# Moving a kernel's on-chip buffers by 32 bytes, and the low parts of its transposed tiles by 832 more

## The chip, the core and the metric

The kernel runs on one core of a Trainium2 chip. The core has a matrix engine (TensorE, PE in the rows, its weight loads PEld), a vector engine (VectorE, DVE), a scalar engine (ScalarE, ACT), GpSimd (POOL) and a queue engine (SyncE, SP), each with its own instruction stream; they meet only at semaphores. All of them work out of one on-chip memory of 128 partitions. Every buffer is a column range that starts at the same byte address in each partition. The metric is the device time of one execution in microseconds (us).

## The reference, cut to what matters

Two transformer blocks over 512 tokens of width 1,024, all in float32:

```
x = x + concat(rms(global_attention(qa, ka, va)), rms(dilated_attention(qb, kb, vb))) @ w_out   # from rms(x) @ w_in
x = x + (gelu(conv(h @ w_up)[gate]) * conv(h @ w_up)[val]) @ w_down                             # h = rms(x)
...
x = x + g1 * concat(ssd_scan(...), windowed_attention(...)) @ w_out_2      # from (rms(x) * (1 + sc1) + sh1) @ w_in_2
x = x + g2 * moe(h2)             # 32 experts, 2 of them per token, each silu(h @ w_gate) * (h @ w_up) @ w_down
return rms(x)
```

The first block's projections (w_in, w_out, w_up, w_down) and the second block's (w_in_2 in three pieces, w_out_2) are plain products of a 512-row activation with a large weight. They are what the change bears on.

## The kernel before, in words

The order of work is written out by hand, one stream per engine. The stages on TensorE are, in time: norm and `w_in` (to 140 us), attention (to 271), `w_out` (to 316), `w_up` with the convolution (323 to 570), `w_down` (576 to 696), the pieces of the second block's input projection, `w_kvd`, `w_zq` and `w_xbc` (707 to 846), the scan woven with windowed attention (to 1013), `w_out2` (to 1058), routing, and the 32 experts (to 1600).

A float32 product in these projections is made of three products in the type fp32r. Each operand is split into a high part (a rounding copy, `hT_high`, `weights_high`) and a low part (what the rounding left, `hT_low`, `weights_low`), and TensorE adds high x high, high x low and low x high into one accumulator. So there are always three matmuls in a row, here called a triple. A matmul has a stationary operand of 128 columns, loaded by a weight load that runs beside the matmul ahead of it, and a moving operand, streamed through. The rows name the moving operand first: `bank<-weights_high,hT_low` streams weights past a stationary `hT_low`.

- In `w_in`, `w_out`, `w_down`, `w_zq`, `w_kvd` and `w_out2` the weights move (512 columns, in the last chunk of `w_in` 256, in `w_kvd` 272), and the activation is stationary.
- In `w_up` and `w_xbc` the activation moves (512 columns), and the weights are stationary.

Where these operands lie: `hT_high` is laid over the buffer `hT`, `weights_high` and `weights_low` over the second and third slot of `ring`. For `w_out`, `w_up`, `w_kvd`, `w_zq`, `w_xbc` and `w_out2` the low part `hT_low` lies in the `arena`, at column `LOW_AT`. For `w_in` the eight rows of the low part are spread: rows 0 to 3 over `hTc` (`hT_low_a`), rows 4 to 6 in the arena at `DIST_AT` (`hT_low_b`), row 7 over `xn` (`hT_low_c`). In `w_down` both parts of the hidden activation lie inside `hT_high` (rows 0 to 3 high, 4 to 7 low), so its rows show `hT_high` for both. A row of `hT_high`, `hT_low` or a weight part is 512 float32 columns, 2,048 bytes, except that weight rows are 1,024 bytes in `w_up` and `w_xbc` and 1,088 in `w_kvd`, and 4,096 where 1,024 weight columns are taken as two halves.

Weights come by DMA into two halves of the first slot of `ring`; ScalarE makes the high part (L963), VectorE the low part (L1788), and TensorE waits for both. The expert stage uses whole float32 operands, read by matmuls without the split: 64 MB of weights for each of gate, up and down are streamed through six slots in `arena` and `ring`.

Of the kernel before, what the change touches and what calls it, by code (L numbers as in the profile page):

```python
# [14 lines left out]
P = 128  # L15
T, CTX, D = 512, 256, 1024
TT, CT = T // P, CTX // P
AT = TT + CT
KT = D // P
# [16 lines left out]
ARENA = 17760  # L36
BIASW = T + (TT - 1) * P
# [121 lines left out]
def two_blocks(nc, consts_d, rope1_d, dist_d, h_d, inp, out):  # L159
    ctx = ExitStack()  # L160
    with ctx:
        cols, _, _ = constants()
        ncols = sum(w for _, w in cols.values())

        def sb(name, shape, dt=F32):
            return ctx.enter_context(nc.sbuf_tensor(name, shape, dt))
# [9 lines left out]
            return v.unsqueeze(len(v.shape)).broadcast_to(list(v.shape) + [n])  # L176


        const = sb("const", [P, ncols])

        def C(name, parts=P):
            a, w = cols[name]
# [4 lines left out]
        hT_at = nc.sbuf_base  # L187
        hT = sb("hT", [P, KT, T])
        hTc_at = nc.sbuf_base
# [21 lines left out]
        arena_at = nc.sbuf_base  # L211
# [3 lines left out]
        LOW_AT = 13312  # L215
        DIST_AT = 14336

        def over(name, shape, column):

            return nc.alloc_sbuf_tensor_at(name, shape, F32R, offset=column)  # L220

        hT_high = over("hT_high", [P, KT, T], hT_at)
        hT_low = over("hT_low", [P, KT, T], arena_at + 4 * LOW_AT)

        low1 = [over("hT_low_a", [P, 4, T], hTc_at), over("hT_low_b", [P, 3, T], arena_at + 4 * DIST_AT),
                over("hT_low_c", [P, 1, T], xn_at + 4 * TT * D)]

        def low_row(name, j):

            return low1[j // 4 + j // 7][:, j % 7 % 4, :] if name == "norm1" else hT_low[:, j, :]  # L230
# [2160 lines left out]
```

## Time and profile before

| | us |
|---|---|
| median of 3 runs | 1617.49 |
| lowest, highest | 1615.98, 1619.42 |
| the profiled execution's own time | 1615.08 |
| its span, first to last instruction | 1613.2 |
| TensorE matmul busy | 1504.9 |
| VectorE busy | 917.4 |
| ScalarE busy | 515.4 |

Matmuls are pipelined, so the duration of one (some 390 ns for 512 columns) is longer than the distance between the starts of two. What a stage costs is read from the distance of the starts. The clock in the profile is the share of TensorE's full speed that was granted: 1.00 is 2.4 GHz, 0.50 is 1.2 GHz.

### The profile page before, as it was taken

How to read it: one execution, taken by the hardware profiler on the slowest of the kernel's cores; microseconds unless marked ns; L12 is line 12 of the kernel's file. 1: busy time of each engine (PE TensorE's matmuls, PEld its weight loads, DVE VectorE, ACT ScalarE, POOL GpSimd, SP SyncE). 2: the span in 40 equal slices, each digit the busy share in tenths (PEclk: the TensorE clock that was granted, in tenths of full speed). 3: DMA queues.
4: the chain of work that ended last, by engine and by line, in shares of the span. 5: the costliest groups of instructions: out<-in, count | busy, mean ns of one | idle time of the engine just before them, and what ended most of it. 6: DMA issues, size and time to landing. Idle time of an engine off the chain costs nothing.

```text
span 1613.2 us, 21217 instructions
## 1 busy us (share of the span) xinstructions
PE 1504.9 (93%) x8183; PEld 1044.9 (65%) x8183; DVE 917.4 (57%) x1701; ACT 515.4 (32%) x938; POOL 99.4 (6%) x132
## 2 busy tenths in 40 slices
PE   7899998999999999999999897988999999999896
PEld 6677666888777778887887686774444443343333
DVE  4845775367777667844665686383454354344435
ACT  4435664343353332242526444321101111010102
POOL 0000000000000000001003123001101000000100
PEclk9999998999999999999999999999999999999999
DMA  7222011155453358703010000564999999999994
GB/s 226 79 79 73 1 47 53 52 171 156 130 144 110 100 180 269 231 27 131 27 53 27 1 1 1 209 259 169 409 401 413 405 405 408 402 408 397 408 413 172
DMA packets 112366, 308.40 MB, mean 191 GB/s; under 512 B 13983, under 2 KB 65535, under 8 KB 90763
## 3 DMA queue, kind: packets, MB, share of 16 engines
q1 hardware_dynamic: 102640, 296.33, 49.3%
q0 software_dynamic: 3200, 7.87, 1.5%
q10 hardware_dynamic: 6427, 2.84, 0.7%
q8 instruction: 67, 1.10, 0.3%
q14 instruction: 32, 0.26, 0.0%
HBM read 306.99 MB, written 4.22 MB: 193 GB/s over the span
## 4 chain that ended last, share of the span: by engine, by line
PE 76%; DVE 9%; DMA 6%; ACT 4%; issue 3%; ACTq 1%; POOL 0%; SPq 0%; DVEq 0%; POOLq 0%
PE bank L1299 70%; PE bank L1302 6%; DMA arena<-in_w_up 5%; ACTq L1029 1%; DVE arena L2167 1%; ACT hT_high L1023 1%; ACT weights_high L963 1%; DVE hTc L2291 1%; ACT xn L1001 1%; DVE ring L2109 0%; DVE hT L2302 0%; DVE xn L1808 0%; DVE x_res L2180 0%; DVE ring L2111 0%; DVE xn L2179 0%
## 5 line engine op out<-in xcount | busy, mean ns | idle before, releaser
L1299 PE MATMUL bank<-weights_high,hT_high 128*128 128x512 f32 (+2 forms) x736 | 256.9, 388 | 13.7 <-ACT arena L1048 4.0
L1299 PE MATMUL bank<-weights_low,hT_high 128*128 128x512 f32 (+2 forms) x560 | 214.3, 383 | 0.0
L1788 DVE TENSOR_TENSOR weights_low<-ring,weights_high 128x2048 fp32r<-128x2048 f32 (+2 forms) x61 | 135.6, 2224 | 137.5 <-ACT weights_high L963 136.6
L963 ACT ACTIVATE weights_high<-ring 128x2048 fp32r<-128x2048 f32 (+2 forms) x61 | 113.4, 1859 | 204.1 <-PE bank L1299 159.2
L1299 PEld LDWEIGHTS bank<-weights_high,hT_high 128*128 128x128 f32 x736 | 140.0, 190 | 42.2 <-issue 7.1
L1299 PE MATMUL bank<-hT_high,weights_high 128*128 128x512 f32 x416 | 164.2, 395 | 0.8 <-DVE hT_low L1826 0.8
L1299 PE MATMUL bank<-hT_low,weights_high 128*128 128x512 f32 x416 | 163.1, 392 | 0.0
L1299 PE MATMUL bank<-hT_high,weights_low 128*128 128x512 f32 x416 | 161.8, 389 | 0.0
L2291 DVE TENSOR_TENSOR hTc<-bank,mod_gain 128x512 f32<-128x512 f32 x32 | 22.1, 692 | 193.7 <-PE bank L1302 193.7
L1299 PE MATMUL bank<-arena,hTc 128*64 128x512 f32 x496 | 115.4, 601 | 8.4 <-DMA arena<-in_w_up 6.7
L1299 PE MATMUL bank<-ring,hTc 128*64 128x512 f32 (+1 forms) x544 | 121.1, 583 | 0.0
L1299 PEld LDWEIGHTS bank<-weights_low,hT_high 128*128 128x128 f32 x560 | 106.8, 191 | 20.4 <-issue 0.2
L1299 PEld LDWEIGHTS bank<-hT_high,weights_high 128*128 128x128 f32 x416 | 78.2, 188 | 21.2 <-issue 3.4
L1266 ACT ACTIVATE hTc<-bank 128x512 f32<-128x512 f32 x32 | 19.1, 597 | 221.1 <-PE bank L1299 221.1
L1299 PEld LDWEIGHTS bank<-hT_high,weights_low 128*128 128x128 f32 x416 | 78.1, 188 | 17.3
L1299 PEld LDWEIGHTS bank<-hT_low,weights_high 128*128 128x128 f32 x416 | 78.1, 188 | 16.4
L1299 PEld LDWEIGHTS bank<-arena,hTc 128*64 128x64 f32 x496 | 38.1, 138 | 77.7 <-issue 77.6
L1299 PEld LDWEIGHTS bank<-ring,hTc 128*64 128x64 f32 (+1 forms) x544 | 41.5, 140 | 71.0 <-issue 69.8
L1299 PE MATMUL bank<-ring,hT 128*64 128x512 f32 x256 | 68.6, 686 | 18.4 <-DVE hT L2302 18.4
L1299 PE MATMUL bank<-weights_high,hT_low 128*128 128x512 f32 (+1 forms) x224 | 85.5, 382 | 0.0
L1302 PEld LDWEIGHTS bank<-const,xn 64*128 64x128 f32 (+1 forms) x464 | 56.5, 198 | 42.5 <-issue 38.6
L1125 ACT ACTIVATE arena<-bank,convw 128x512 f32<-128x512 f32 x44 | 34.2, 778 | 148.4 <-PE bank L1299 148.4
(326 smaller groups left out, 2452.7 us busy)
## 6 DMA issues: line engine op xcount, KB each, us to landing
arena<-in_w_up SPq DMA_DIRECT2D x32, 1024.0 KB, 19.7
arena<-in_w_down SPq DMA_DIRECT2D x16, 2048.0 KB, 21.9
ring<-in_w_gate SPq DMA_DIRECT2D x32, 1024.0 KB, 16.9
ring<-in_w_up SPq DMA_DIRECT2D x32, 1024.0 KB, 19.0
ring<-in_w_down SPq DMA_DIRECT2D x16, 2048.0 KB, 20.4
arena<-in_w_gate SPq DMA_DIRECT2D x30, 1024.0 KB, 17.8
xn<-in_w_ada SPq DMA_DIRECT2D x48, 512.0 KB, 4.5
ring<-in_w_up SPq DMA_DIRECT2D x44, 512.0 KB, 5.1
```

The source lines that it names most:

```text
L963: high_ready.tick(s.activation(part_view(w_high, key), raw_view(key), ACT.Copy), k)
L1001: squared.tick(s.activation(junk[:, a:b], src(t)[:, a:b], ACT.Square, accum_out=sums[:, t * n + i:t * n + i + 1]), (name, t, a))
L1023: hT_act.tick(s.activation(dst, bank[:, 0:dst.shape[1]], ACT.Identity, scale=sc, bias=sh), k)
L1029: act.dma_start(dst, src).then_inc(more_in, 16)
L1125: tap_mid.tick(s.activation((conv_g, conv_v)[gv][:, f % 2, :], bank[:, :], ACT.Identity, scale=convw[:, 44 + ch:45 + ch], bias=convw[:, 13 ...
L1266: s.activation(gu[:, par, :], ps[1][:, :], ACT.Copy).then_inc(gu_ready, 1)
L1299: return nc.tensor.matmul(o, lhsT, rhs, start=start, stop=stop)
L1302: return nc.tensor.transpose(o, i, ident[0:n, 0:n])
L1788: low_ready.tick(v.tensor_tensor(part_view(w_low, key), raw_view(key), part_view(w_high, key), ALU.subtract), k)
L2167: ins = v.tensor_scalar(decay[:, i % 3, g * 4 + h, :], bank[:, h * P:(h + 1) * P], sm[:, 7, a:a + 1], 0.0, ALU.subtract, ALU.min)
L2291: v.tensor_tensor(xT[:, par, :, :], ps[0][:, :].rearrange("p (j n) -> p j n", j=KT), wide(mod_gain[:, 2, :], BLK), ALU.mult).then_inc(xt_s ...
```

## The change

Buffers are placed one behind the other, each rounded up to 32 bytes. `const` was 7,896 bytes long, and what follows it started at 32 modulo 64. It is now padded to a multiple of 16 columns, 7,936 bytes, so that everything behind it lies 32 bytes further on. And the low parts in the arena, `hT_low` and `hT_low_b`, move by a computed `LINED_UP` of 208 columns (832 bytes) more. The high parts then lie a whole number of 2,048 bytes away.

```
-        const = sb("const", [P, ncols])
+        const = sb("const", [P, -(-ncols // 16) * 16])
...
-        hT_low = over("hT_low", [P, KT, T], arena_at + 4 * LOW_AT)
-
-        low1 = [over("hT_low_a", [P, 4, T], hTc_at), over("hT_low_b", [P, 3, T], arena_at + 4 * DIST_AT),
+        LINED_UP = (hT_at - arena_at - 4 * LOW_AT) % (4 * T) // 4
+        hT_low = over("hT_low", [P, KT, T], arena_at + 4 * (LOW_AT + LINED_UP))
+
+        low1 = [over("hT_low_a", [P, 4, T], hTc_at), over("hT_low_b", [P, 3, T], arena_at + 4 * (DIST_AT + LINED_UP)),
                 over("hT_low_c", [P, 1, T], xn_at + 4 * TT * D)]
+
+        assert LOW_AT + LINED_UP + KT * T <= ARENA and LINED_UP + 3 * T <= 2 * BIASW
```

Start addresses in bytes, worked out from the shapes in the program:

| buffer | before | mod 64 | mod 2,048 | after | mod 64 | mod 2,048 |
|---|---|---|---|---|---|---|
| `hT_high` | 40,800 | 32 | 1,888 | 40,832 | 0 | 1,920 |
| `hT_low_a` | 57,184 | 32 | 1,888 | 57,216 | 0 | 1,920 |
| `hT_low_c` | 81,760 | 32 | 1,888 | 81,792 | 0 | 1,920 |
| `ring` | 89,952 | 32 | 1,888 | 89,984 | 0 | 1,920 |
| `weights_high` | 106,336 | 32 | 1,888 | 106,368 | 0 | 1,920 |
| `weights_low` | 122,720 | 32 | 1,888 | 122,752 | 0 | 1,920 |
| `gates` | 140,992 | 0 | 1,728 | 141,024 | 32 | 1,760 |
| `arena` | 152,608 | 32 | 1,056 | 152,640 | 0 | 1,088 |
| `hT_low` | 205,856 | 32 | 1,056 | 206,720 | 0 | 1,920 |
| `hT_low_b` | 209,952 | 32 | 1,056 | 210,816 | 0 | 1,920 |

Some small vectors and `gates` go the other way, from 0 to 32 modulo 64. No instruction is added, taken out or moved on any engine, and no wait and no DMA differs but in its addresses.

## Rows read from the trace of the kernel before

**Rows 1.** The page: busy time of TensorE; the chain that ended last, by engine.

```profile
PE 1504.9 (93%) x8183; PEld 1044.9 (65%) x8183; DVE 917.4 (57%) x1701; ACT 515.4 (32%) x938; POOL 99.4 (6%) x132
...
PE 76%; DVE 9%; DMA 6%; ACT 4%; issue 3%; ACTq 1%; POOL 0%; SPq 0%; DVEq 0%; POOLq 0%
```

**Rows 2.** Busy time by stage: w_in, w_out, w_up, w_down, experts.

```profile
core 0: us, PE busy (x) PEld busy (x) DVE busy (x) ACT busy (x) POOL busy (x), PEclk, DMA share, GB/s
18.70:140.00 121.30, 113.25 (x564) 94.53 (x564) 67.31 (x131) 46.73 (x92) 0.00 (x0) 0.97 0.31 95
271.00:316.00 45.00, 44.57 (x194) 36.32 (x195) 13.62 (x16) 11.60 (x17) 0.00 (x0) 1.00 0.17 47
323.00:570.00 247.00, 246.80 (x1075) 198.91 (x1076) 173.53 (x204) 95.95 (x104) 0.00 (x0) 1.00 0.47 138
576.00:696.00 120.00, 119.63 (x528) 99.10 (x529) 86.99 (x96) 37.05 (x36) 0.00 (x0) 1.00 0.61 202
1150.00:1600.00 450.00, 424.73 (x2192) 184.07 (x2188) 192.52 (x314) 48.21 (x89) 36.06 (x53) 0.97 0.98 393
```

**Rows 3.** Matmul groups by form: count | busy us, mean ns.

```profile
L1299 PE MATMUL bank<-weights_high,hT_high 128*128 128x512 f32 x672 | 237.4, 395 | 10.0 <-DVE hT_low_a L1826 3.5 <-ACT arena L1048 2.8 <-DVE hT_low L1826 2.6
...
L1299 PE MATMUL bank<-hT_high,weights_high 128*128 128x512 f32 x416 | 164.2, 395 | 0.8 <-DVE hT_low L1826 0.8
...
L1299 PE MATMUL bank<-weights_high,hT_low 128*128 128x512 f32 x192 | 75.6, 394 | 0.0
...
L1299 PE MATMUL bank<-weights_high,hT_low_b 128*128 128x512 f32 x48 | 19.0, 395 | 0.0
...
L1299 PE MATMUL bank<-weights_high,hT_high 128*128 128x256 f32 x32 | 9.3, 290 | 1.2 <-ACT arena L1048 1.2
```

**Rows 4.** Timeline, w_down: first and last of 20 such rows, start first.

```profile
599.84 0.39 PE L1299 MATMUL bank<-weights_low,hT_high 128*128 128x512 f32 x1
...
612.76 0.39 PE L1299 MATMUL bank<-weights_low,hT_high 128*128 128x512 f32 x1
```

**Rows 5.** Timeline, w_zq: first and last of 18 such rows.

```profile
740.14 0.39 PE L1299 MATMUL bank<-weights_high,hT_low 128*128 128x512 f32 x1
...
751.93 0.39 PE L1299 MATMUL bank<-weights_high,hT_low 128*128 128x512 f32 x1
```

**Rows 6.** Timeline, w_up: first and last of 18 such rows.

```profile
361.27 0.39 PE L1299 MATMUL bank<-hT_low,weights_high 128*128 128x512 f32 x1
...
372.95 0.39 PE L1299 MATMUL bank<-hT_low,weights_high 128*128 128x512 f32 x1
```

**Rows 7.** Timeline, 256-column chunk of w_in: 7 triples apart, then 12 apart.

```profile
131.02 0.28 PE L1299 MATMUL bank<-weights_high,hT_low_a 128*128 128x256 f32 x1
...
133.54 0.28 PE L1299 MATMUL bank<-weights_high,hT_low_a 128*128 128x256 f32 x1
...
134.33 0.28 PE L1299 MATMUL bank<-weights_high,hT_low_b 128*128 128x256 f32 x1
...
138.59 0.28 PE L1299 MATMUL bank<-weights_high,hT_low_b 128*128 128x256 f32 x1
```

**Rows 8.** Timeline, w_xbc: whole float32 operands, 16 records of 256 columns.

```profile
792.24 3.62 PE L1299 MATMUL bank<-hTc,ring 128*128 128x256 f32 x16
```

**Rows 9.** Busy time in the first 2.8 us of w_in, columns as in Rows 2.

```profile
19.00:21.80 2.80, 2.80 (x7) 2.12 (x7) 2.80 (x4) 1.49 (x1) 0.00 (x0) 0.50 0.98 347
```

**Rows 10.** Timeline of that window: two matmuls that are three apart.

```profile
19.67 0.63 PE L1299 MATMUL bank<-weights_high,hT_low_a 128*128 128x512 f32 x1
...
20.95 0.63 PE L1299 MATMUL bank<-weights_high,hT_low_a 128*128 128x512 f32 x1
```

**Rows 11.** One VectorE operation with x_res, and with gates: ns min/median/max.

```profile
L2003 DVE TENSOR_TENSOR x_res<-bank,x_res x8: 681/692/692, 688.0 to 696.4; 128x512 f32<-128x512 f32 x8
...
L2179 DVE TENSOR_TENSOR xn<-bank,gates x8: 691/692/692, 1048.5 to 1058.2; 128x512 f32<-128x512 f32 x8
```

**Rows 12.** What TensorE waited for in w_in: us in total, times, longest.

```profile
PE bank L1302 <- DVE arena L1893: 4.0, 2, 2.6
PE bank L1299 <- ACT arena L1048: 4.0, 3, 1.8
```

## The prediction

> **What bounds the kernel now.** I read the page's shares first, then busy time by stage, then the timeline inside the stages. The chain that ended last is TensorE for 76% of the span [rows 1], and in w_out, w_up and w_down TensorE is busy for 99% of the stretch or more, while VectorE reaches 173.5 of 247.0 us at most and the DMA share stays at or under 0.61 [rows 2]. In these stages the distance between two matmul starts is the time of the kernel. The experts are different: there the DMA share is 0.98 for 450 us [rows 2]. That stage starts on TensorE's work and lasts as long as its weights take, so what is won ahead of it should move it forward whole.
>
> So the question is what sets the distance. I take three starts at a time, since each output is made of triples. In w_down 19 triples take 612.76 − 599.84 = 12.92 us, 680.0 ns each [rows 4]. In w_zq 17 take 11.79 us, 693.5 ns [rows 5]. In w_up 17 take 11.68 us, 687.1 ns [rows 6]. The reader is to see two things.
>
> First, all of these are longer than the array needs: 512 columns at 2.4 GHz are 213.3 ns, a triple 640. Matmuls of whole float32 operands, which take two cycles a column, come much nearer: 16 of 256 columns take 3.62 us; with the last one's 0.38 us of length taken off, 15 distances are 216 ns for the same 512 cycles [rows 8]. They want half as many bytes per cycle. And at a granted clock of 0.50 [rows 9] three fp32r matmuls are 1.28 us apart, 427 ns each, which is 512 columns at 1.2 GHz and nothing more [rows 10]. What is lost appears only where a column is wanted every 0.42 ns: it lies in reading, not in the array.
>
> Second, the triples differ by nearly equal steps: 680.0, 687.1, 693.5. A step of 6.67 ns is 16 columns at 2.4 GHz, 64 bytes of float32. 680.0 is 102 steps, 686.7 is 103, 693.3 is 104. The 256-column chunk fits as well: with `hT_low_a` 2.52 us over 7 triples is 360 ns, 54 steps [rows 7]. I read a step as the reading of one 64-byte line. A row of 2,048 bytes has 32 lines, but from a start at 32 modulo 64, as all operands here have, it touches 33. w_down's matmul takes 34 steps: 33 lines and one more.
>
> **The change, part by part.** Nothing is added or removed, so the sum is made of distances.
>
> The low parts. w_down, where all operands lie at one address modulo 2,048, costs 102 steps a triple, and w_zq, with the same form of matmul but `hT_low` at 1,056 against 1,888, costs 104 [rows 4, 5]. w_out and w_out2 have the operands and order of w_zq. I take it that equal offsets make these 102. In w_up, where `hT_low` is the moving operand, no row shows equal offsets: between 103 steps kept and 102 I take 102, the value of the only stage that has equal offsets. Counts: 192 triples in w_out, w_zq and w_out2, 416 in w_up and w_xbc, 48 in w_in [rows 3]. Gain: 192 × 13.5 ns = 2.6 us, 416 × 7.1 = 3.0, 48 × 13.5 = 0.6; 6.2 us, or 3.2 with the other bound for w_up.
>
> In the Trainium skill, "SBUF — State Buffer", section "Who interferes with whom", says that PE never waits on anyone and that contention comes from one shared port pair alone. By it neither offset would matter and the sum would be nought. Rows 4 and 5 disagree: one form, one clock, 680.0 against 693.5 ns.
>
> The 64 bytes. No fp32r operand here starts at 0 modulo 64, so the trace doesn't show an aligned one. Bounds: nothing gained (34 steps stay), or all down to the 216 ns of rows 8, where reading is no limit. Between them lies one line less, 33 steps, 220.0 ns, 660 a triple. I take 33: the line that is touched twice goes, and I see no reason why the other step should. For a triple of 256 columns that is 51 steps, 340 ns.
>
> Sum with 660 a triple: w_up and w_xbc 416 × 27.1 ns = 11.3 us; w_down 176 × 20.0 = 3.5 (the 672 rows of high by high are 128 of w_in, 192 of the three w_zq-like stages, and two for each of w_down's 176 triples [rows 3]); w_out, w_zq and w_out2 192 × 33.5 = 6.4; w_in's 512-column triples 80 × 20.0 + 48 × 33.5 = 3.2, its 32 of 256 columns × 20 = 0.6; w_kvd, 32 triples of 272 columns, no row, by one step for each matmul 32 × 20 = 0.6. Together 25.6 us. Of w_in's 3.8 I take back half: TensorE waits there 8.0 us for ScalarE and VectorE [rows 12], whose chains don't get shorter, so a faster matmul partly waits longer. Elsewhere the two engines have room: the highest load is w_up's, 173.5 us of VectorE in a stage that falls from 247 to about 237 [rows 2]. Net 23.7 us.
>
> The other engines. `gates` starts at 0 modulo 64 before, `x_res` at 32, and one VectorE operation of one shape takes a median of 692 ns with either [rows 11]. I cost VectorE and ScalarE at nothing; the buffers that go from 0 to 32 (`gates`, small vectors) for the same reason too. For the DMAs no row separates destinations by alignment. Bounds: nothing, or one 32-byte piece in each 8 KB row of weights, 1 in 256 of the 450 us, 1.8 us, either way. I take nothing.
>
> **How this stands to the runs.** The sum is against the profiled execution, 1613.2 us of span and 1615.1 in all, 2.4 under the median of 1617.5. I take 23.7 from the median: **1594 us**.
>
> **The rivals.**
>
> 1. *Both extra steps go* (216 ns): another 12 ns for each of 416 + 176 + 192 + 128 = 912 triples of 512 columns, 10.9 us, so 1583. For it: float32 matmuls reach 216 at 32 modulo 64 [rows 8]; in the 256-column chunk the triples around `hT_low_b` (three of four) take 4.26/12 = 355 ns where 360 is usual [rows 7], so the second step is not always paid. Against: w_down pays it with equal offsets, every time. In the Trainium skill, "TensorE: Matmul & The Clock Gate", section "Back-to-back issue gap", gives columns / 2.4 + 2.5 ns at the full clock, 215.8 ns for 512 columns. Rows 4 to 6 all lie above it; rows 8 agree.
>
> 2. *Alignment does nothing*, only the offset counts: 6.2 us, 1611 (1614 if w_up keeps 103 steps). For it: the steps could be TensorE's own rhythm and not lines. Against: a row would then be 32 lines, and two steps of each matmul have no cause. In the Trainium skill, "Advanced Engine Details and Errata", section "SBUF Cachelines", gives lines of 16 bytes, on which a start at 32 sits as well as one at 64; by it this rival holds, and no row here shows steps of 16 bytes.
>
> 3. *Slower: the streams collide in step.* With equal offsets and whole lines, the stationary load and the moving stream of each matmul would meet on the same line places, and a matmul pays 35 steps, 233.3 ns, 700 a triple. For it: in the 256-column chunk, unequal offsets were the faster ones [rows 7]. Against: w_down, equal everywhere, is the fastest of the 512-column stages. Price: 416 × 12.9 + 176 × 20 + 192 × 6.5 + 80 × 20 + 48 × 6.5 ns = 5.4 + 3.5 + 1.2 + 1.9 = 12 us, so 1629.5. It decides once a triple costs more than about 687 ns, today's mean over these 912 triples.
>
> 4. *Nothing moves at the end*: the offsets' difference is due to something else in w_zq, or the expert stage gives the gain back because its DMAs wait for something that doesn't move. 1617. Against: its loads wait for slots that TensorE frees, and TensorE's start of that stage depends on all stages ahead. The skill's rule that PE never waits would end here too; rows 4 and 5 speak against it.
>
> **How the numbers follow.** Forecast 0.42, rival 1 0.20, rival 2 0.20, rival 3 0.10, rival 4 0.08. The likeliest case's own range is 1589 to 1599 (w_in's waits, a DMA share of 1.8 us either way). The first three cases hold 0.82; the range from 1579 (rival 1 with w_in's gain kept) to 1613 (rival 2) takes in them and little else. A measurement of this kernel can tell 0.2%, 3.2 us, from no change. Faster: the first three less a small part of rival 2, 0.81; same: that part and rival 4, 0.09; slower: rival 3, 0.10.
>
> **What would show it.** In the changed profile: w_down's triples at 660 ns (rival 1: 648; rival 2: 680); w_zq's and w_up's the same as w_down's; float32 pairs still at 216; VectorE's 692 ns still there; the expert stage as long as now, but starting some 24 us earlier. Wrong would be the forecast if w_down keeps 680, if w_up stays apart from w_down, or if the experts' 450 us grow.

## The result and the profile after

| | before, us | after, us |
|---|---|---|
| median of 20 runs each, on the same chip | 1617.18 | 1612.32 |
| lowest, highest | 1613.57, 1624.03 | 1609.38, 1621.11 |
| span of the profiled execution | 1613.2 | 1610.4 |

The ratio is 0.9968, with a 95% interval from 0.9958 to 0.9978: 5.2 us faster, between 3.6 and 6.8. The forecast was 23.7 us. What came is the second rival, where the alignment does nothing and only the offset of the low parts counts (6.2 us).

The page of the kernel after, busy time and chain by engine, answers to [rows 1]. TensorE is busy for 93% of the span and leads the chain as before, with 2.3 us less of matmul time:

```profile
PE 1502.6 (93%) x8183; PEld 1044.8 (65%) x8183; DVE 916.8 (57%) x1701; ACT 515.8 (32%) x938; POOL 99.3 (6%) x132
...
PE 75%; DVE 8%; DMA 8%; ACT 4%; issue 3%; ACTq 1%; SPq 0%; POOL 0%; DVEq 0%; POOLq 0%
```

The timeline of the kernel after, first and last of the same runs of triples as in [rows 4 to 7], in order of time: the `hT_low_b` part of the 256-column chunk (12 triples apart), w_up (17 apart), w_down (19 apart), w_zq (17 apart).

```profile
134.48 0.28 PE L1302 MATMUL bank<-weights_high,hT_low_b 128*128 128x256 f32 x1
...
138.80 0.28 PE L1302 MATMUL bank<-weights_high,hT_low_b 128*128 128x256 f32 x1
...
360.99 0.39 PE L1302 MATMUL bank<-hT_low,weights_high 128*128 128x512 f32 x1
...
372.55 0.39 PE L1302 MATMUL bank<-hT_low,weights_high 128*128 128x512 f32 x1
...
599.68 0.39 PE L1302 MATMUL bank<-weights_low,hT_high 128*128 128x512 f32 x1
...
612.60 0.39 PE L1302 MATMUL bank<-weights_low,hT_high 128*128 128x512 f32 x1
...
739.82 0.39 PE L1302 MATMUL bank<-weights_high,hT_low 128*128 128x512 f32 x1
...
751.38 0.39 PE L1302 MATMUL bank<-weights_high,hT_low 128*128 128x512 f32 x1
```

w_up takes 11.56 / 17 = 680.0 ns a triple (687.1 before), w_zq 680.0 (693.5 before), w_down 12.92 / 19 = 680.0, exactly as before. All 512-column triples now have w_down's pace, and w_down, where the change moves every operand by 32 bytes and no operand against another, gained nothing. The 256-column chunk got slower with `hT_low_b`: 4.32 / 12 = 360 ns, 355 before.

To see what that is worth by stage, here is the group of matmuls with `hT_low` in each stage: duration of one (min/median/max), then its first and its last start. Before, for w_out, w_up, w_zq, w_xbc and w_out2:

```profile
L1299 PE MATMUL bank<-weights_high,hT_low x64: 389/392/403, 272.0 to 315.6; 128*128 128x512 f32 x64
L1299 PE MATMUL bank<-hT_low,weights_high x352: 388/392/394, 323.5 to 569.3; 128*128 128x512 f32 x176
L1299 PE MATMUL bank<-weights_high,hT_low x64: 390/390/396, 733.2 to 776.9; 128*128 128x512 f32 x64
...
L1299 PE MATMUL bank<-hT_low,weights_high x64: 387/392/394, 778.0 to 845.4; 128*128 128x512 f32 x64
...
L1299 PE MATMUL bank<-weights_high,hT_low x64: 389/396/403, 1014.1 to 1057.7; 128*128 128x512 f32 x64
```

The same groups after:

```profile
L1302 PE MATMUL bank<-weights_high,hT_low x64: 389/389/393, 272.2 to 315.0; 128*128 128x512 f32 x64
L1302 PE MATMUL bank<-hT_low,weights_high x352: 389/389/393, 322.9 to 566.4; 128*128 128x512 f32 x176
L1302 PE MATMUL bank<-weights_high,hT_low x64: 389/389/398, 730.3 to 773.1; 128*128 128x512 f32 x64
...
L1302 PE MATMUL bank<-hT_low,weights_high x64: 389/389/395, 774.3 to 841.4; 128*128 128x512 f32 x64
...
L1302 PE MATMUL bank<-weights_high,hT_low x64: 389/389/397, 1010.9 to 1053.7; 128*128 128x512 f32 x64
```

From first to last start, w_out goes from 43.6 to 42.8 us, w_up from 245.8 to 243.5, w_zq from 43.7 to 42.8, w_xbc from 67.4 to 67.1, w_out2 from 43.6 to 42.8: 5.1 us together, close to the measured 5.2. The starts also show where gains get lost in these two executions. w_out begins 0.2 us later, so nothing of a gain in w_in shows. w_xbc ends 4.0 us earlier, but w_out2 begins only 3.2 earlier: the scan gives back 0.8 us. There the granted clock was 1.00 from 800 to 930 us and 0.96 from 930 to 1010 before, 0.98 and 0.98 after; that this is the reason is not shown. At the end of w_out2 the execution is 4.0 us ahead and at its end 2.8. One execution of each kernel doesn't show how much the experts keep; the ratio above, over 20 runs each, is the better measure.

VectorE's two operations, of [rows 11], after:

```profile
L2006 DVE TENSOR_TENSOR x_res<-bank,x_res x8: 681/692/692, 685.1 to 693.5; 128x512 f32<-128x512 f32 x8
...
L2182 DVE TENSOR_TENSOR xn<-bank,gates x8: 691/692/692, 1044.7 to 1054.2; 128x512 f32<-128x512 f32 x8
```

692 ns still, with `x_res` now at 0 modulo 64 and `gates` at 32, and 2.9 and about 3.9 us earlier.

### The profile page after: what moved, and what is told of

Its sections match the earlier page's. It is cut to its first block, busy times and chain, and to the rows that moved or that the text cites. A ratio compares the mean times of both kernels' runs of the same rounds, so it can differ in the third digit from the quotient of the medians.

```text
span 1610.4 us, 21217 instructions
## 1 busy us (share of the span) xinstructions
PE 1502.6 (93%) x8183; PEld 1044.8 (65%) x8183; DVE 916.8 (57%) x1701; ACT 515.8 (32%) x938; POOL 99.3 (6%) x132
## 2 busy tenths in 40 slices
DMA packets 112367, 308.40 MB, mean 192 GB/s; under 512 B 13984, under 2 KB 65536, under 8 KB 90764
## 4 chain that ended last, share of the span: by engine, by line
PE 75%; DVE 8%; DMA 8%; ACT 4%; issue 3%; ACTq 1%; SPq 0%; POOL 0%; DVEq 0%; POOLq 0%
PE bank L1302 69%; DMA arena<-in_w_up 7%; PE bank L1305 6%; ACTq L1032 1%; DVE arena L2170 1%; ACT hT_high L1026 1%; ACT weights_high L966 1%; DMA ring<-in_w_in 1%; DVE hTc L2294 1%; DVE ring L2112 0%; DVE x_res L2183 0%; DVE ring L2114 0%; DVE hT L2305 0%; DVE xn L2182 0%; SPq L765 0%
## 5 line engine op out<-in xcount | busy, mean ns | idle before, releaser
L1302 PE MATMUL bank<-weights_low,hT_high 128*128 128x512 f32 (+2 forms) x560 | 213.3, 381 | 0.0
L1302 PE MATMUL bank<-arena,hTc 128*64 128x512 f32 x496 | 118.9, 616 | 6.3 <-DMA arena<-in_w_up 4.7
L1305 PE MATMUL bank<-const,arena 128*128 128x128 f32 x429 | 67.9, 282 | 14.7 <-ACT arena L1085 4.9
```

Of the source, the lines that this page charges most:

```text
L1302: return nc.tensor.matmul(o, lhsT, rhs, start=start, stop=stop)
L1305: return nc.tensor.transpose(o, i, ident[0:n, 0:n])
```

## The experiments

### The change in two halves

The first kernel has the padding alone:

```
-        const = sb("const", [P, ncols])
+        const = sb("const", [P, -(-ncols // 16) * 16])
```

> Only const is padded: every buffer starts at 0 modulo 64, the low parts in the arena stay 832 bytes off. Theory 1 (only the equal offset counts, the start modulo 64 does nothing): the time of before within 0.2%; triples 693 ns in w_zq, 687 in w_up, 680 in w_down, as before. Rival (the start modulo 64 gives a part of the gain, or is needed for it): faster by 0.1 to 0.3%, and triples of w_zq or w_up below 693 and 687.

Measured: 1620.17 us (12 runs) against 1617.79 of the kernel before, ratio 1.0002 [0.9985, 1.0019]. (The ratio is an estimate over all runs; the quotient of the two medians is 1.0015, inside the interval.) Its timeline, first and last of 18 rows in w_up and in w_zq, with all operands of these matmuls now at 0 modulo 64:

```profile
361.11 0.39 PE L1299 MATMUL bank<-hT_low,weights_high 128*128 128x512 f32 x1
...
372.78 0.39 PE L1299 MATMUL bank<-hT_low,weights_high 128*128 128x512 f32 x1
...
739.85 0.39 PE L1299 MATMUL bank<-weights_high,hT_low 128*128 128x512 f32 x1
...
751.63 0.39 PE L1299 MATMUL bank<-weights_high,hT_low 128*128 128x512 f32 x1
```

686.5 and 692.9 ns a triple, the paces of before. The interval alone would leave room for 2 or 3 us either way, but the paces don't: the 64-byte start is worth nothing in them.

The second kernel has the move of the low parts alone, so that these operands still start at 32 modulo 64:

```
-        hT_low = over("hT_low", [P, KT, T], arena_at + 4 * LOW_AT)
+        LINED_UP = (hT_at - arena_at - 4 * LOW_AT) % (4 * T) // 4
+        hT_low = over("hT_low", [P, KT, T], arena_at + 4 * (LOW_AT + LINED_UP))
...
-        low1 = [over("hT_low_a", [P, 4, T], hTc_at), over("hT_low_b", [P, 3, T], arena_at + 4 * DIST_AT),
+        low1 = [over("hT_low_a", [P, 4, T], hTc_at), over("hT_low_b", [P, 3, T], arena_at + 4 * (DIST_AT + LINED_UP)),
```

> Only the low parts move by 832 bytes; every buffer still starts at 32 modulo 64. Theory 1: the whole gain, ratio to before about 0.997, triples of 680 ns in every stage. Rival (0 modulo 64 is needed as well): less than two thirds of the gain, and triples above 680 in w_zq or w_up.

Measured: 1613.28 us against 1617.79, ratio 0.9971 [0.9955, 0.9988]. Its w_zq, first and last of 18 rows:

```profile
740.13 0.39 PE L1302 MATMUL bank<-weights_high,hT_low 128*128 128x512 f32 x1
...
751.69 0.39 PE L1302 MATMUL bank<-weights_high,hT_low 128*128 128x512 f32 x1
```

11.56 / 17 = 680.0 ns. This half alone gives the whole gain.

### Which offset counts

To measure the offset by itself, a small kernel runs series of 32 matmuls in fp32r, one series per source line, with nothing beside them:

```
for k in range(32):
    r = k % 8                       # row of 2,048 bytes
    matmul(bank, stationary at row r + s bytes, moving at row r + m bytes)
```

> Twenty series of 32 fp32r matmuls each, nothing else running, instead of the two blocks (the output is not the reference's). Moving and stationary operands at chosen offsets. Theory 1 (the two steps above 32 are no lines touched twice): series a (both at 0) and b (both at 32) alike, 226.7 ns from start to start; 256 columns 120 ns in k and l. Theory of the forecast (33 lines for 32): a 220, b 226.7. Rival (the steps come from the weight load meeting the moving stream): 64 or 32 stationary columns (n, o) or another offset of the stationary operand (c, e to j, p) bring 220 or 216 ns.

Its timeline; each row is one series of 32 (start, us from the first start to the last end). The lines are, with moving offset and stationary offset in bytes: L74 (0, 0), L75 (32, 32), L76 (0, 32), L77 (32, 0), L78 (0, 64), L79 (0, 128), L81 (0, 512), L82 (0, 1024), L89 (0, 1216). The distance of two matmuls is the distance between the starts of two neighbouring series, divided by 32.

```profile
17.70 10.47 PE L74 MATMUL bank<-parts 128*128 128x512 f32 x32 [17.70 <-ACT parts L65]
28.01 7.44 PE L75 MATMUL bank<-parts 128*128 128x512 f32 x32
35.29 7.63 PE L76 MATMUL bank<-parts 128*128 128x512 f32 x32
42.76 7.63 PE L77 MATMUL bank<-parts 128*128 128x512 f32 x32
50.23 7.62 PE L78 MATMUL bank<-parts 128*128 128x512 f32 x32
57.69 7.61 PE L79 MATMUL bank<-parts 128*128 128x512 f32 x32
...
72.44 7.42 PE L81 MATMUL bank<-parts 128*128 128x512 f32 x32
79.69 7.42 PE L82 MATMUL bank<-parts 128*128 128x512 f32 x32
...
120.28 7.50 PE L89 MATMUL bank<-parts 128*128 128x512 f32 x32
127.62 3.93 PE L90 MATMUL bank<-parts 128*128 128x256 f32 x32
```

Both operands at 32: 7.28 / 32 = 227.5 ns. Both at 0: L74 begins at 427 ns a matmul, the pace of [rows 10], and its last six distances are 226.7 ns on average, as the steady ones of L75 are. (Steady distances are those between neighbouring starts once a series has settled.) One of them at 32, the other at 0: 233.4, whichever it is; 64 apart: 233.1. At 512 apart 226.6 again, and 256 and 1,024 give the same by their steady distances (226.7 ns). So the good places repeat every 256 bytes, not only every 2,048 as the change lines them up, and for starts at multiples of 32 the distance of the two operands counts, not where both start. One series breaks this: a moving operand at 16 with the stationary one at 0 takes 231.7 ns by its steady distances, while the other way round, 16 for the stationary one, costs nothing (226.7). And the price of a bad place isn't set by the offset modulo 256 alone: at 1,216 (`hT_low` against `weights_high` in w_zq before, 1,056 − 1,888 modulo 2,048) a matmul takes 7.34 / 32 = 229.4 ns, and at 192, the same modulo 256, 233.4 in the small kernel further down. The rival in the expectation, 220 or 216 ns with fewer stationary columns or at another offset, fell: none of the series with 512 columns lies under 226.6, and 64 and 32 stationary columns take 230.0 and 231.7.

The Trainium skill, "Advanced Engine Details and Errata", section "SBUF Cachelines", gives lines of 16 bytes, on which a start at 32 modulo 64 sits as well as one at 0. That agrees with the padding (ratio 1.0002). The 233.4 ns at 32 apart are an effect of another size, with a period of 256.

Back in the layer, two kernels test the period: the move of the low parts alone, by 256 bytes less than the change's 832, and by 64 bytes less.

```
-        LINED_UP = (hT_at - arena_at - 4 * LOW_AT) % (4 * T) // 4
+        LINED_UP = 144
```

> The low parts' move alone, but by 576 bytes instead of 832, that is 256 bytes less. Theory A (offset modulo 256 bytes): triples of 680 ns in every 512-column stage, and the time of the low parts' move alone, ratio 0.997. Rival (the full multiple of 2,048, one row of 512 columns, is needed): triples of 687 to 700 ns in w_up and w_zq, ratio 1.000 or above.

Measured: 1614.53 us (10 runs) against 1619.11, ratio 0.9968 [0.9953, 0.9983]. Its w_zq:

```profile
740.08 0.39 PE L1302 MATMUL bank<-weights_high,hT_low 128*128 128x512 f32 x1
...
751.64 0.39 PE L1302 MATMUL bank<-weights_high,hT_low 128*128 128x512 f32 x1
```

680.0 ns. The other has `LINED_UP = 192`:

> The low parts' move alone, but by 768 bytes instead of 832, that is 64 bytes less. Theory A (offset modulo 256 bytes): the low parts stand against the high parts as before the change modulo 256, so triples of 693 ns in w_zq and 687 in w_up, and ratio 1.000, the whole gain gone. Rival (what counts is another property of the new place, for instance its distance from the weights or the 832 bytes as such): 680 ns stays, ratio 0.997.

Measured: 1620.42 us (10 runs) against 1619.11, ratio 1.0004 [0.9987, 1.0021]. Its w_up and w_zq:

```profile
361.06 0.39 PE L1302 MATMUL bank<-hT_low,weights_high 128*128 128x512 f32 x1
...
372.74 0.39 PE L1302 MATMUL bank<-hT_low,weights_high 128*128 128x512 f32 x1
...
739.91 0.39 PE L1302 MATMUL bank<-weights_high,hT_low 128*128 128x512 f32 x1
...
751.70 0.39 PE L1302 MATMUL bank<-weights_high,hT_low 128*128 128x512 f32 x1
```

687.1 and 693.5 ns, the paces of before to the digit. Before the change the low parts lay 832 bytes short of a full row from the high ones, which is 64 short of a multiple of 256; 192 columns (768 bytes) more leave just those 64. The theory of 256 bytes foretold both kernels. The rival of a full row fell with the first, and that of some other property of the new place with the second.

The small kernel doesn't account for the size of the loss in w_zq. In w_zq and in w_up one matmul of the three in a triple has its operands at unequal places before the change. At 233.4 instead of 226.7 ns that one would make a triple of 687 ns. w_up's 687.1 fits, w_zq's 693.5 are twice that loss. Why is open.

### Can the last two steps go?

226.7 ns are still 11 ns more than the 216 of [rows 8]. Is there an offset that takes them away, which would make a kernel faster than the changed one?

> Only series of 32 single matmuls with nothing beside them; the layer is left out, so the output isn't the reference's. Fifteen of the series are fp32r with the moving operand at offset 0, others are forms of reading less. Theory A (only the stationary start against the moving start modulo 256 bytes counts, and 226.7 ns for 512 columns is the best there is): every offset from 48 to 240 bytes in series b to l gives between 226.7 and 233.3 ns, none less. Theory B (the last two steps of 6.67 ns can be shifted away too): at least one of the offsets gives 220 ns or 216 ns. Theory C (the two steps come from reading the moving columns): a moving operand that is one column, broadcast (series m), gives 213 to 216 ns, and fp32 and bf16 operands (o, p, q) show no difference by offset; if the steps are a rhythm of this form of matmul instead, m stays at 226.7 ns.

The timeline of that kernel, rows as above: L104 is 192 bytes apart, L107 240; L108 has a moving operand of one column that is read again and again, L109 a stationary one; L110 and L111 have whole float32 operands, 256 columns, at 0 and at 64.

```profile
89.57 7.63 PE L104 MATMUL bank<-parts 128*128 128x512 f32 x32
97.04 7.62 PE L105 MATMUL bank<-parts 128*128 128x512 f32 x32
...
111.97 7.44 PE L107 MATMUL bank<-parts 128*128 128x512 f32 x32
119.25 7.07 PE L108 MATMUL bank<-parts 128*128 128x512 f32 x32
126.15 7.57 PE L109 MATMUL bank<-parts 128*128 128x512 f32 x32
133.56 13.97 PE L110 MATMUL bank<-whole 128*128 128x256 f32 x64
147.38 13.98 PE L111 MATMUL bank<-whole 128*128 128x256 f32 x64
```

192 apart 7.47 / 32 = 233.4 ns; 240 apart (that is 16 below the period) 227.5. With the first small kernel all sixteen offsets of the stationary operand from 0 to 240 in steps of 16 are measured: 0, 16 and 240 take 226.7 by their steady distances, the others 230.0 to 234.1, and none is better. Theory B falls: of these offsets none would make the matmuls of 512 columns faster than in the changed kernel. A moving operand of one column takes 6.90 / 32 = 215.6 ns with a normal stationary operand: the two steps come with reading the moving columns, as theory C has it. A stationary operand of one column doesn't help (7.41 / 32 = 231.6). Float32 takes 13.82 / 64 = 215.9 with operands at equal offsets, and 215.8 by the steady distances at 64: there the offset doesn't count. bf16, at equal offsets alone, takes 215.8.

The Trainium skill, "TensorE: Matmul & The Clock Gate", section "Back-to-back issue gap", gives columns / 2.4 + 2.5 ns as the gap of an isolated matmul at the full clock, an estimated 215.8 ns for 512 columns. Here the streams of bf16 and of a single moving column agree with it (215.6 to 215.8), and 256 columns of float32 take as long (215.9); fp32r with 512 different columns doesn't reach it at any measured offset.

One more kernel of such series asks what in the reading it is:

> Only series of 32 single fp32r matmuls with nothing beside them; the layer is left out, so the output isn't the reference's. What are the last two steps of 6.67 ns, which no offset took away (226.7 ns for 512 columns, against 215.9 where the moving operand is one column)? Theory X (the two reads collide: while a moving operand streams, the next stationary operand is read, and both come to the same place modulo 256 bytes): a stationary operand that is one column too (b) gives 216 ns; a moving operand of few columns that repeat (c of 16 columns, d of 64, r of 128) still collides and stays above 220 ns; the two steps are the same for 480, 448 and 320 columns (g, h, i: 213.3, 200.0 and 146.7 ns); with a stationary operand at +64 (t) a moving operand of one column stays at 216 ns. Theory Y (a fixed price of a long moving read): the repeated columns c, d and r give 216 ns, and only the whole 512 different columns cost 226.7. For stationary operands that alternate between offset 0 and 64 (p), as high and low parts do in the layer, theory X gives between 226.7 and 233.3 ns, and with 256 in the place of 64 (q) 226.7 ns.

Its timeline. L97: both operands one column. L98 to L100: the moving operand repeats 16, 64 and 256 columns. L101: every second column of 1,024. L102 to L104: 480, 448 and 320 columns.

```profile
38.55 7.07 PE L97 MATMUL bank<-parts 128*128 128x512 f32 x32
45.45 7.92 PE L98 MATMUL bank<-parts 128*128 128x512 f32 x32
53.21 7.44 PE L99 MATMUL bank<-parts 128*128 128x512 f32 x32
60.48 7.42 PE L100 MATMUL bank<-parts 128*128 128x512 f32 x32
67.74 14.66 PE L101 MATMUL bank<-parts 128*128 128x512 f32 x32
82.22 7.12 PE L102 MATMUL bank<-parts 128*128 128x480 f32 x32
89.17 6.76 PE L103 MATMUL bank<-parts 128*128 128x448 f32 x32
95.78 4.85 PE L104 MATMUL bank<-parts 128*128 128x320 f32 x32
100.47 3.95 PE L105 MATMUL bank<-parts 128*128 128x256 f32 x32
```

Both operands one column: 6.90 / 32 = 215.6 ns. 16 columns that repeat: 242.5, more than 512 different ones; 64 and 256 that repeat: 227.2 and 226.9. Theory Y, a fixed price of a long read, falls: a short read that comes back to the same 64 bytes costs more than the long one. With the stationary operand 64 bytes off, the 16 columns take the same 242.2 by their steady distances. Theory X, a collision of two reads, foretold that such moving operands stay above 220, that stationary operands at 0 and 64 in turn lie between (230.1 ns), that 0 and 256 in turn cost nothing (226.6), and that one moving column with a stationary operand at 64 stays at 216 (215.9). It also had the 146.7 of 320 columns. It missed two numbers: 480 columns take 217.2 ns where 213.3 was expected, and 448 take 206.6 for 200.0, so the loss is not always two steps. Every second column takes 452.5 ns, twice as long. What is shown is that the loss depends on the places that the moving operand reads and on how far the stationary one lies from them. That the read that collides with it is the weight load for the next matmul is argued, not shown: no run here separates it from the load of the same one. In the records of the first small kernel a weight load of 188 ns starts some 3 ns after each matmul and is by its order the next one's, which fits; but whether a record's start is also the start of the reading is not shown.

## Why the prediction was wrong, step by step

- **The step that failed: "Between them lies one line less, 33 steps, 220.0 ns, 660 a triple. I take 33."** It carried 19.4 of the 25.6 us. w_down has the same 680.0 ns at 32 and at 0 modulo 64, the padding alone gives 1.0002 [0.9985, 1.0019], and in the small kernel two operands at 32 take the time of two at 0. The bound named beside it, nothing gained, was the outcome. The reading behind it, that a step is one 64-byte line and that a start at 32 touches one more, fitted the 512-column distances of the trace (not the 355 ns of [rows 7]), but no row of that trace had another start to test it on.
- **The low parts: 6.2 us.** Right in kind, and near in size. 104 and 103 steps became 102 in every stage, w_up's included, where the choice between 103 and 102 was open. By stages: w_out 0.8 of 0.9 us, w_up 2.3 of 2.5 (352 × 7.1 ns), w_zq and w_out2 0.9 and 0.8 of 0.9 each, w_xbc 0.3 of 0.5. The measured 5.2 us [3.6, 6.8] hold the 6.2. The condition taken, one address modulo 2,048, was stricter than needed: modulo 256 does it (ratio 0.9968 with 256 bytes less).
- **w_in's waits.** The prediction took back half of w_in's gain. In the profiled executions none of it arrived: w_out starts 0.2 us later than before. TensorE's three largest waits there sum to 12.0 us (11.5 before, of which the prediction counted 8.0), and the 256-column chunk lost 5 ns a triple. But a single execution doesn't settle 0.6 us: w_out's first start with `hT_low` is 271.8 us with the padding alone, 274.4 with the low parts' move, and 274.5 with 64 bytes less, the kernel without a gain.
- **The other engines at nothing.** VectorE's 692 ns held at both alignments, and the DMAs moved the same 308.40 MB with a share of 0.97 in the expert stage (0.98 before).
- **The rivals.** Rival 1 (216 ns) fell with w_down. Rival 3 had a true half: the places of the two operands do act on each other. But equal offsets are the best case at 512 columns, not the worst. At 256 columns lining up does cost something: 360 ns for 355. Rival 2 was argued against with "two steps of each matmul have no cause". They come with the columns that the moving operand reads (215.6 ns when it is one column), and not with the start of a row.
- **The range.** The measured 1612.3 us lie outside the forecast's own 1589 to 1599, and inside the whole range only because that reached up to rival 2, which had a chance of 0.20. Its lower end, 1579, is 2 us under its own terms: rival 1 with w_in's gain kept is 1617.5 − 25.6 − 10.9 = 1581.
- **The rule that PE waits on nobody.** The Trainium skill, "SBUF — State Buffer", section "Who interferes with whom", also calls TensorE's two read ports, for the moving operand and for the weight load, independent. For fp32r the runs disagree: 64 bytes between the operands make 233.1 ns of 226.6, with no other engine at work.

## What to carry to other kernels

Where fp32r matmuls of 512 columns stream back to back, put moving and stationary operands at equal places modulo 256 bytes, and read from the distance of starts, not from the length of a matmul, whether that is so. A theory that fits the distances in a trace is still untested in the one quantity that this trace never varies; there, "nothing changes" deserves as good a chance as the theory. An edit of two independent parts is cheapest to understand as two kernels.

## What the runs showed that was not expected

- The distance of fp32r matmuls of 512 columns depends on the offset of the two operands: 226.7 ns with the stationary one at 0, 16 or 240 bytes, and again at 256, 512 and 1,024; 229 to 234 ns at the other offsets measured. Both at 32 take what both at 0 take; the moving operand alone at 16 is an exception that stays open (231.7 ns).
- At 256 columns the best offset is another: 120.0 ns with equal offsets, 113.3 ns at 64 apart, 117.8 to 118.6 at 32, 96, 128, 192 and 1,216. A layout that lines up the long matmuls is not the best for the short ones.
- Fewer stationary columns don't make it faster: 64 of them take 230.0 ns, 32 take 231.7, against 226.7 for 128 at equal offsets.
- A moving operand that repeats 16 columns is slower (242.5 ns) than one of 512 different columns, and one that repeats a single column is the fastest (215.6 ns).
